# Moving a small decode batch of a hybrid decoder layer: its projections and attention into the first half's steps, the rest into a fifth short block of the last step

## The chip, the cores and the metric

The kernel is one program that runs on all 8 cores of one Trainium2 chip. Every core works on its own data, and no core waits for another. The metric is the device time in microseconds (us) of the slowest core. A core's engines are TensorE (PE in the profile; PEld is its weight load), VectorE (DVE), ScalarE (ACT), GpSimd (POOL) and SyncE (SP, which here only starts DMA transfers). Each engine has its own instruction stream, works through it in order, and waits on semaphores of the others.

## The reference, cut to what matters

One decoder layer, applied to 4 prompts of 8192 tokens and, with the same weights, to 32 short sequences of 4 new tokens each (the "sample"), which have a cache of 2048 older keys and values:

```
xn = rmsnorm(x)
u, gate, q, k, v = split(xn @ w_in)                  # 1024 -> 5 x 512
uc = causal_conv4(u)                                 # sample: state_conv goes before
r, i = sigmoid(block_diag(uc, w_a)), sigmoid(block_diag(uc, w_x))
a = exp(-8 * r * softplus(-lam))
h[t] = a[t]*h[t-1] + sqrt(1 - a[t]^2) * (i*uc)[t]    # sample: state_lru is h[-1]
y_lru = h * gelu(gate)
y_att = dilated attention over keys at distances 0..128 step 1, 0..512 step 4, 0..2048 step 16
x = x + concat(rmsnorm(y_lru), rmsnorm(y_att)) @ w_out
x = x + (silu(xn2 @ w_gate) * (xn2 @ w_up)) @ w_down  # xn2 = rmsnorm(x), 1024 -> 2816 -> 1024
y = rmsnorm(x)
```

It returns y of prompts and sample, the last three u and the last h of each sequence, the last 2048 keys and values of each prompt, and the sample's new keys and values.

## The kernel before, in words

A core has half of one prompt and four of the 32 sample sequences (16 tokens). It walks its half in steps n of 512 tokens (SUB). **Steps 0 to 7 (the first half, "halo steps")** go over the 4096 tokens before the core's own: they compute u, convolution, gates and scan only to carry the recurrence's state, and from step 4 on keys and values too. **Steps 8 to 15** are the core's own tokens. A step of the second half has three phases that the code names by what runs in them: AC (the next step's projections, this step's output projection and second norm, four blocks of 128 rows each), GU (gate and up projection of the feed-forward part, 22 column tiles f, with the next step's gates between them) and DB (the down projection, 22 tiles in two passes, with the next step's attention between them). Weights of the second half are streamed from DRAM through a ring of 8 tiles (`mem_r`) by SP; wi_s, wg_s, wu_s and wd_s are bf16 copies which POOL writes to DRAM during the first half (`pool_piece`).

**The sample is a 17th step** (SMP = 16) with one block of 16 rows. Its projections are the "next step's projections" of AC(15), its gates lie in GU(15), and its attention stands in DB(15) in place of a next step's: for each of the four sequences q, POOL loads the cache in f32 (`pool_cache`, 16 loads of 256 KB), PE transposes the keys in f32 (`pe_smp_keys`), ACT copies them (`act_cache`), then scores, exponentials, masks and values follow. Then comes a step 16 of its own: AC, GU and DB with 16 rows, for which SP loads all 66 weight tiles of GU and DB again; then the final states are transposed and stored.

**A halo step's order.** DVE runs, for the four channel blocks c: scan of the step before, convolution (`dve_conv`), normalising of the next step's block (`dve_xnb`), and the gate product of the block before (`dve_w`); then the last `dve_w` and the transposed copies (`dve_xnT`). PE runs the projections with a gate matmul pair (`pe_gate`) after each convolution and transposes (`pe_T`) of the next step's blocks between. ACT copies u, keys and values out, and runs tanh, decay and, behind a function table load, the square roots. `gate_bank` gives the PSUM banks of a gate pair: in steps 0 to 7 two pairs in turn, so that the pair of block c waits for `dve_w` of c - 2.

Of the kernel before, what the change touches and what calls it, by code (L numbers as in the profile page):

```python
# [12 lines left out]
D = 1024  # L13
# [87 lines left out]
def groups(n):  # L101

    out = [("u", c) for c in range(4)]
    if n >= 8:
        out += [("g", c) for c in range(4)] + [("q", c) for c in range(4)]
    if n >= 4:
        out += [("k", c) for c in range(4)]
        if n >= 12:
            out += [("w", blk) for blk in range(1 if n == SMP else 4)]
        out += [("v", blk) for blk in range(1 if n == SMP else 4)]  # L110
    if n == SMP:
        out += [("s", q) for q in range(4)]
    return out


def emit(nc, known):
# [67 lines left out]
    with st:  # L184
# [16 lines left out]
        ones_b = sb("ones_b", [128, 2], BF16)  # L201
# [33 lines left out]
        kT_s = sb("kT_s", [128, 4, 16], BF16)  # L235

# [1716 lines left out]
```

## Time and profile before

| | |
|---|---|
| median of 3 runs | 2414.19 us (2413.78 to 2415.79) |
| the profiled execution's own time | 2418.6 us |
| its span, slowest core | 2417.1 us |
| spans of the 8 cores | 2405.0 to 2417.1 us |
| PE busy | 1925.1 us (80%) |
| DVE, ACT, POOL busy | 1189.7, 996.0, 500.3 us |
| DMA | 373.18 MB, mean 154 GB/s |
| mean granted TensorE clock | 0.905 |

The span runs from the first to the last instruction on the slowest core; "busy" is the time in which an engine executes. The granted clock is the share of full speed that TensorE got. Halo steps take about 44 us each; a step of the second half takes some 200 to 210 us and is full of PE work.

### The profile page before, as it was taken

The page shows a single profiled execution, that of the slowest core. Times are in us where ns is not written, and L with a number is a line of the kernel's source. Part 1 is how long each engine was busy: PE and PEld are TensorE (multiplying, and loading weights), DVE is VectorE, ACT ScalarE, POOL GpSimd, SP SyncE. Part 2 cuts the span into 40 slices and gives each one's busy share as a digit, 9 for nine tenths or more (in the row PEclk, how much of TensorE's full clock was granted, in tenths as well). Part 3 has the DMA queues.
Part 4 walks back from the last instruction along what each step waited for, and adds up shares of the span by engine and source line. Part 5 has one row for each costly group of instructions (what it writes and reads, how often), then busy time and mean ns, then how long its engine had stood idle before and what let it go on. Part 6 is the DMA issues. An engine that isn't in the chain of part 4 may idle for free.

```text
span 2417.1 us, 39323 instructions; the slowest of 8 cores (2405.0 to 2417.1 us)
## 1 busy us (share of the span) xinstructions
PE 1925.1 (80%) x12526; PEld 958.3 (40%) x12734; DVE 1189.7 (49%) x1823; ACT 996.0 (41%) x1486; POOL 500.3 (21%) x731
## 2 busy tenths in 40 slices
PE   0445677569978998998899899989988998598744
PEld 0212233344444444444444444444444444344422
DVE  1778877545355434545553554445444535522121
ACT  2665665442534345353424434452534244232120
POOL 3546654420011000101110111012011101301210
PEclk9757888759999999999999999999999999898766
DMA  6556785394624652563365247425634652565536
GB/s 142 173 157 189 213 290 171 97 131 157 181 73 145 188 148 70 188 187 87 126 201 170 62 145 232 125 84 180 208 92 118 198 149 62 175 198 171 170 111 215
DMA packets 173296, 373.18 MB, mean 154 GB/s; under 512 B 29382, under 2 KB 35398, under 8 KB 173098
## 3 DMA queue, kind: packets, MB, share of 16 engines
q1 hardware_dynamic: 142666, 282.96, 38.9%
q0 software_dynamic: 30432, 87.71, 12.7%
q8 instruction: 110, 1.80, 0.3%
q14 instruction: 88, 0.72, 0.1%
HBM read 324.79 MB, written 57.32 MB: 158 GB/s over the span
## 4 chain that ended last, share of the span: by engine, by line
PE 63%; DVE 14%; ACT 8%; issue 8%; DMA 3%; SPq 2%; POOL 1%; DVEq 0%; ACTq 0%; POOLq 0%
PE psum L825 25%; PE psum L852 12%; PE psum L654 8%; PE psum L766 4%; PE psum L646 4%; ACT mem_g L1237 3%; DVE mem_w L1360 3%; PE psum L729 3%; DVE mem_w L1390 2%; PE psum L704 2%; DVE mem_g L1559 2%; DVE mem_g L1444 1%; PE psum L907 1%; PE psum L725 1%; DMA mem_r<-wu_s 1%
## 5 line engine op out<-in xcount | busy, mean ns | idle before, releaser
L825 PE MATMUL psum<-mem_g,mem_r 128*128 128x512 bf16 (+1 forms) x3104 | 627.4, 356 | 25.1 <-DMA mem_r<-wu_s 10.8
L825 PEld LDWEIGHTS psum<-mem_g,mem_r 128*128 128x128 bf16 x3168 | 286.8, 99 | 349.8 <-issue 24.6
L1237 ACT ACTIVATE mem_g<-psum 128x1024 bf16<-128x1024 f32 x224 | 229.2, 1023 | 353.6 <-PE psum L704 211.8
L852 PE MATMUL psum<-mem_r,mem_g 128*128 128x512 bf16 (+1 forms) x1365 | 350.1, 396 | 20.5 <-DVE xnT L1301 9.3
L1531 DVE TENSOR_TENSOR mem_g<-mem_q,psum 128x512 bf16<-128x512 f32 (+1 forms) x198 | 123.9, 629 | 429.0 <-PE psum L825 341.8
L1196 ACT ACTIVATE mem_q<-psum 128x512 f32<-128x512 f32 (+1 forms) x198 | 108.3, 551 | 356.9 <-PE psum L825 333.1
L654 PE MATMUL psum<-xnT,mem_r 128*128 128x512 bf16 (+1 forms) x995 | 205.6, 355 | 13.3 <-DVE mem_q L1314 10.8
L852 PEld LDWEIGHTS psum<-mem_r,mem_g 128*128 128x128 bf16 (+1 forms) x1452 | 138.1, 101 | 160.0 <-issue 43.5
L729 PE MATMUL psum<-mem_g,mem_kv 128*128 128x128 bf16 x1280 | 107.7, 232 | 70.6 <-DVE mem_g L1559 48.6
L1559 DVE TENSOR_TENSOR mem_g<-mem_g,mxa 128x1024 bf16<-128x1024 bf16 x128 | 98.8, 777 | 119.2 <-ACT mem_g L1237 119.1
L654 PE MATMUL psum<-xnT,mem_g 128*128 128x512 bf16 x500 | 130.7, 422 | 24.2 <-DVE xnT L1301 9.8
L1802 POOL TENSOR_TENSOR mem_x<-mem_q 128x512 bf16<-128x512 bf16 (+1 forms) x36 | 41.4, 1152 | 464.8 <-DVE mem_q L1399 378.6
L654 PEld LDWEIGHTS psum<-xnT,mem_r 128*128 128x128 bf16 x1024 | 91.2, 99 | 111.7 <-issue 15.2
L766 PE MATMUL psum<-mem_o,mem_q 128*128 128x512 bf16 (+1 forms) x518 | 126.9, 401 | 7.4 <-DVE mem_g L1444 6.2
L1360 DVE SCALAR_TENSOR_TENSOR mem_w<-u_main,cw,mem_w 128x512 f32<-128x512 f32 x144 | 119.3, 829 | 15.1
L1673 POOL TENSOR_SCALAR rstd_x<-ssq_x 128x1 f32<-128x1 f32 (+1 forms) x65 | 18.6, 286 | 521.1 <-ACT mem_x L1000 381.9
L729 PEld LDWEIGHTS psum<-mem_g,mem_kv 128*128 128x128 bf16 x1280 | 81.3, 103 | 92.8 <-issue 90.1
L1810 POOL TENSOR_TENSOR mem_x<-mem_q 128x512 bf16<-128x512 bf16 (+1 forms) x36 | 37.0, 1032 | 363.6 <-DVE mem_q L1549 320.3
L680 PE MATMUL psum<-mem_u,Wa_bd 128*128 128x512 bf16 x58 | 25.2, 435 | 102.3 <-ACT mem_u L1051 100.8
L603 PE MATMUL psum<-ident_b,mem_x 128*128 128x128 bf16 (+1 forms) x520 | 46.7, 246 | 71.7 <-DVE mem_x L1293 56.1
L1033 ACT ACTIVATE mem_kv<-psum 128x512 bf16<-128x512 f32 x48 | 28.4, 593 | 172.0 <-PE psum L646 172.0
L1556 DVE TENSOR_TENSOR mem_g<-mem_g,m 128x1024 bf16<-128x1024 bf16 x64 | 44.8, 700 | 106.5 <-ACT mem_g L1237 106.4
(193 smaller groups left out, 2704.9 us busy)
## 6 DMA issues: line engine op xcount, KB each, us to landing
mem_r<-wg_s SPq DMA_DIRECT2D x198, 256.0 KB, 4.0
mem_r<-wu_s SPq DMA_DIRECT2D x198, 256.0 KB, 3.9
mem_r<-wd_s SPq DMA_DIRECT2D x198, 256.0 KB, 2.7
mem_r<-wi_s SPq DMA_DIRECT2D x160, 256.0 KB, 3.4
mem_o<-xs SPq DMA_DIRECT2D x40, 512.0 KB, 5.6
mem_g<-xs SPq DMA_DIRECT2D x32, 512.0 KB, 5.3
o_y<-mem_g SPq DMA_DIRECT2D x32, 512.0 KB, 3.3
mem_x<-xs SPq DMA_DIRECT2D x24, 512.0 KB, 4.2
```

The source lines that it names most:

```text
L646: m = pe.matmul(bank(pb)[0:m_rows, :].rearrange("p (c d) -> p c d", c=4), lhsT=xnT[:, kc, rows], rhs=w[:, k0:k0 + 4, kc, :], start=(kc == ...
L654: m = pe.matmul(bank(pb)[:, 0:NT], lhsT=w[:, k0, kc, :], rhs=xnT[:, kc, 0:NT], start=(kc == 0), stop=(kc == 7))
L704: m = pe.matmul(out, lhsT=kh[:, r:r + 509:4], rhs=qh[:, r * 128:(r + 1) * 128], start=True, stop=True)
L729: m = pe.matmul(ob[:, r * 128:(r + 1) * 128], lhsT=Vr[:, (n - 4 + kb) % 5, r * VR + hs:r * VR + hs + 128], rhs=ex, start=False, stop=(u == ...
L766: m = pe.matmul(bank(P(n) + 2 * h + z)[0:bs, :], lhsT=y[:, c, ts], rhs=w_out_bf[:, 4 * z + c, h * 512:(h + 1) * 512], start=(c == 0), stop ...
L825: m = pe.matmul(bank(b0 + (w == "u"))[:, 0:NT], lhsT=ring[:, slot_of(n, k), kc, :], rhs=xn2T[:, kc, 0:NT], start=(kc == 0), stop=(kc == 7))
L852: m = pe.matmul(bank(Q(n) + blk)[0:bs, :], lhsT=hmid[:, f, blk * bs:(blk + 1) * bs], rhs=wd[:, (f % 2) * 512:(f % 2 + 1) * 512], start=(f ...
L1196: act.activation(out=sg[f % 2][:, 0:NT], in_=bank(ffn_bank(n, f))[:, 0:NT], func=AF.Silu).then_inc(*act_ffn.on(n, "sg", f))
L1237: act.activation(out=E[g % 3], in_=bank(P(n), 2), func=AF.Exp, scale=0.125).then_inc(*act_att.on(m, "exp", g))
L1360: dve.scalar_tensor_tensor(out=uv, in0=taps[j], scalar=cw[:, c, j:j + 1], in1=uv, op0=ALU.mult, op1=ALU.add).then_inc(*dve_gates.on(n, *(( ...
L1531: dve.tensor_tensor(out=hmid[:, f, 0:NT], in0=sg[f % 2][:, 0:NT], in1=bank(b0 + 1)[:, 0:NT], op=ALU.mult).then_inc(*dve_ffn.on(n, "h", f))
L1559: m = dve.tensor_tensor(out=e2, in0=e2, in1=mxa[:, :].unsqueeze(1).to_broadcast([128, 2, 512]), op=ALU.mult)
```

## The change

It drops step 16. The sample's tokens are normalised at the start. Step 3 gets two more projection groups, ("S","ug") and ("S","qk"), and step 4 two, ("S","w") and ("S","v"), from the resident weights. Step 4 runs the sample's convolution and gates, step 5 its scans. Sequence q = 0..3 has its key transposes (bf16), key copies, scores and exponentials in step q + 4, and its mask, values and heads in step q + 5 (for q = 3 in step 8). POOL loads the cache with DMAs that cast f32 to bf16, four of 1 MB for each sequence: keys and values of sequence 0 in step 3, keys of q at the end of step q + 3, values of q in step q + 4. To free two PSUM banks, gate pairs of steps 4 to 7 have one pair of banks. The loads of V windows of steps 4 to 8, which were spread over the steps, all stand behind step 7. In step 15, a fifth block of 16 rows runs in the output projection, in GU (eight more matmuls with 16 columns for each weight tile) and in DB, and shares the weight tiles in the ring; the state transposes lie in DB(15).

```diff
@@ groups, gate_bank, pe_gate
+    if n == 3:
+        out += [("S", "ug"), ("S", "qk")]
...
+    if n == 4:
+        out += [("S", "w"), ("S", "v")]
...
-            return (2 + 2 * (c % 2) if n < 8 else 4 if n == 8 else P(n)) + x
+            return (2 + 2 * (c % 2) if n < 4 else 2 if n < 8 else 4 if n == 8 else P(n)) + x
...
-            if n < 8:
+            if n < 4:
                 if c >= 2:
                     pe.wait_ge(*dve_gates.at(n, "w", c - 2))
...
             elif c > 0:
                 pe.wait_ge(*dve_gates.at(n, "w", c - 1))
@@ pe_GU, pe_DB
+                        if n == LAST:
+                            for kc in range(8):
+                                pe.matmul(bank(Q(n) + 2 + (w == "u"))[:, 16 * f:16 * f + 16], lhsT=ring[:, slot_of(n, k), kc, :], rhs=xn2T_s[:, kc, :], start=(kc == 0), stop=(kc == 7))
...
+            if n == LAST:
                 for j in range(2 * NFF):
                     pe_down(pe, n, j)
+                    if j in (6, 16):
+                        pe_states(pe, j == 16)
                 return
@@ pe_smp_keys (new), pe_smp_scores, pe_halo
+            if i == 0:
+                pe.wait_ge(*ck_in.at(q, 1))
+                pe.wait_ge(*(dve_smp.at(q - 1, "y", 1) if q else act_smp.at("i")))
+            else:
+                pe.wait_ge(*act_smp.at(q, "kT", i - 1))
...
             pe_groups(pe, n, 0, 6)
+            if n > 4:
+                pe_smp_values(pe, n - 5)
             pe_gate(pe, n, 0)
...
             pe_T(pe, n + 1, 3)
+            if n >= 4:
+                pe_smp_keys(pe, n - 4, 3)
+                pe_smp_scores(pe, n - 4)
@@ act_halo
             act_decay(act, n, 3)
+            if n == 4:
+                act_smp_keys(act, q, 2)
+            if n >= 4:
+                act_smp_keys(act, q, 3)
+                act_smp_exp(act, q)
             act.preload_act_table_set("sqrt_and_others")
@@ dve_halo, dve_first
+                if n > 4 and c == 0:
+                    dve_smp_mask(dve, n - 5)
...
+                if n > 4 and c == 1:
+                    dve_smp_heads(dve, n - 5)
...
+                if c == 0:
+                    dve_smp_mask(dve, 3)
+                    dve_smp_heads(dve, 3)
@@ pool_keys, pool_values (new)
+                pool.wait_ge(*pe_smp.at(q - 1, "kT", 3))
+            pool.dma_start(out=Kc[:, 0:4, :], in_=ck[q, 1536:2048, :].rearrange("(b p) d -> p b d", p=128)).then_inc(*ck_in.on(q, 0))
+            pool.dma_start(out=Kc[:, 4:8, :], in_=ck[q].rearrange("(p s) d -> p s d", s=16)[:, 0:4, :]).then_inc(*ck_in.on(q, 1))
```

What it does to the order of the instructions is seen at three places. In these rows psum is what a matmul writes, then the loaded operand and the streamed one, and the shape is that of the result. PE, end of halo step 5 before (L680 and L681 are the gate pair, L646 a value group, L603 the transposes of the next step's tokens, L654 the next step's projections):

```order
L680 MATMUL psum<-mem_u,Wa_bd 128x512
L681 MATMUL psum<-mem_u,Wx_bd 128x512
L646 MATMUL psum<-mem_g,xnT 128x512 x8
L603 MATMUL psum<-ident_b,mem_x 128x128 x16
L654 MATMUL psum<-xnT,mem_g 128x512 x48
```

The same place after (L692 and L693 are the gate pair, L657 values, L610 transposes, L665 projections; L928 transposes two key blocks of a sequence, L938 are its scores against the cache and the new keys):

```order
L657 MATMUL psum<-mem_g,xnT 128x512 x16
L928 MATMUL psum<-ident_b,mem_kv 128x128 x8
L692 MATMUL psum<-mem_u,Wa_bd 128x512
L693 MATMUL psum<-mem_u,Wx_bd 128x512
L657 MATMUL psum<-mem_g,xnT 128x512 x8
L610 MATMUL psum<-ident_b,mem_x 128x128 x16
L928 MATMUL psum<-ident_b,mem_kv 128x128 x8
L938 MATMUL psum<-qT_s,mem_kv 128x4 x64
L938 MATMUL psum<-qT_s,kT_s 4x4 x8
L665 MATMUL psum<-xnT,mem_g 128x512 x48
```

Key transposes now stand ahead of the gate pair and behind the token transposes, and the scores stand ahead of the next step's first projections. ACT at the end of halo step 5 before (L1060 and L1062 are tanh, L1033 copies values, L1069 and L1075 are the decay, L1081 the square roots, L1000 squares of the next tokens):

```order
L1060 ACTIVATE mem_t<-psum,b_a 128x512
L1062 ACTIVATE psum<-psum,b_x 128x512
L1033 ACTIVATE mem_kv<-psum 128x4x2x64
L1069 ACTIVATE mem_t<-mem_t,cvec 128x512
L1075 ACTIVATE mem_q<-mem_t 128x512
L1110 ACT_TABLE_LOAD
L1081 ACTIVATE mem_g<-mem_g,quarter_t 128x512 x3
```

and after, at the end of step 4, which has two key copies here where steps 5 to 7 have one (L1095 and L1101 are the decay, L1125 copies keys, L1132 and L1133 are the exponentials, L1106 and L1185 the square roots):

```order
L1095 ACTIVATE mem_t<-mem_t,cvec 128x512
L1101 ACTIVATE mem_q<-mem_t 128x512
L1125 ACTIVATE mem_kv<-psum 128x1024 x2
L1132 ACTIVATE mem_kv<-psum 128x128
L1133 ACTIVATE mem_kv<-psum 4x16
L1180 ACT_TABLE_LOAD
L1106 ACTIVATE mem_g<-mem_g,quarter_t 128x512 x3
L1106 ACTIVATE mem_q<-mem_q,quarter_t 128x512
L1185 ACTIVATE mem_kv<-mem_kv,quarter_t 128x64
```

Key copies and exponentials moved in ahead of the table load and the square roots. PE, the end of the program before (L742 is the sum of squares, L766 the output projection, L776 the transposes, L825 gate and up, L852 down, all with 16 rows):

```order
L742 MATMUL psum<-ones_b,mem_x 16x1 x8
L766 MATMUL psum<-mem_o,mem_q 16x512 x16
L776 MATMUL psum<-ident_b,mem_g 128x16 x8
L825 MATMUL psum<-mem_g,mem_r 128x16 x352
L852 MATMUL psum<-mem_r,mem_g 16x512 x44
```

and the end of AC(15) and the start of GU(15) after (L776 is the output projection, L786 the transposes, L837 and L839 gate and up):

```order
L776 MATMUL psum<-mem_o,mem_q 128x512 x16
L786 MATMUL psum<-ident_b,mem_g 128x128 x8
L776 MATMUL psum<-mem_o,y_s 16x512 x16
L786 MATMUL psum<-ident_b,mem_g 128x128 x8
L786 MATMUL psum<-ident_b,mem_g 128x16 x8
L837 MATMUL psum<-mem_kv,mem_r 128x16 x8
L839 MATMUL psum<-mem_g,mem_r 128x512 x8
```

The 16-row work went into the last own step: one more output block ahead of GU(15), and a 16-column pass ahead of every 512-column pass.

## Rows read from the trace of the kernel before

**Rows 1.** Windows, core 2: busy us and count by engine, clock, DMA share.

```profile
core 2: us, PE busy (x) PEld busy (x) DVE busy (x) ACT busy (x) POOL busy (x), PEclk, DMA share, GB/s
...
269.00:312.00 43.00, 28.69 (x133) 12.54 (x136) 35.83 (x45) 28.54 (x47) 29.15 (x37) 0.88 0.74 231
312.00:356.00 44.00, 30.94 (x134) 13.51 (x136) 32.92 (x45) 28.39 (x47) 25.27 (x36) 0.81 0.97 307
2065.00:2124.00 59.00, 36.37 (x311) 18.69 (x314) 33.00 (x45) 14.99 (x32) 24.49 (x38) 0.80 0.69 220
2124.00:2200.00 76.00, 75.61 (x354) 34.54 (x360) 18.48 (x42) 25.71 (x53) 0.00 (x0) 1.00 0.57 163
2200.00:2321.00 121.00, 92.90 (x870) 56.39 (x879) 25.21 (x135) 21.14 (x41) 26.51 (x52) 0.79 0.42 139
2321.00:2417.00 96.00, 39.39 (x446) 20.82 (x445) 21.10 (x59) 13.15 (x37) 8.41 (x19) 0.61 0.65 204
```

**Rows 2.** DVE, end of step 5: start, us, line, operation, releaser of the wait before.

```profile
295.66 3.13 DVE L1360 SCALAR_TENSOR_TENSOR mem_w<-mem_q,cw,mem_w 128x512 f32<-128x512 f32 x3
...
301.99 1.27 DVE L1372 SCALAR_TENSOR_TENSOR mem_w<-psum,mem_w 128x512 f32<-128x512 f32 x2
...
312.38 0.55 DVE L1357 TENSOR_SCALAR mem_w<-u_main,cw,cb 128x512 f32<-128x512 f32 x1 [3.42 <-ACT u_main L1018]
```

**Rows 3.** PE, end of step 5.

```profile
299.82 0.38 PE L680 MATMUL psum<-mem_u,Wa_bd 128*128 128x512 bf16 x1 [1.59 <-ACT mem_u L1051]
...
304.01 1.21 PE L603 MATMUL psum<-ident_b,mem_x 128*128 128x128 bf16 x16 [1.87 <-DVE xnT L1301]
```

**Rows 4.** ACT, end of step 5.

```profile
304.44 1.28 ACT L1110 ACT_TABLE_LOAD   x1
```

**Rows 5.** PE, small and large matmuls in AC(15) and DB(15).

```profile
2076.65 0.55 PE L654 MATMUL psum<-xnT,mem_r 128*128 128x16 bf16 x16
2077.05 3.18 PE L766 MATMUL psum<-mem_o,mem_q 128*128 128x512 bf16 x14
...
2110.43 13.11 PE L646 MATMUL psum<-mem_r,xnT 128*16 128x512 bf16 x48 [0.25 <-issue]
...
2219.59 0.95 PE L920 MATMUL psum<-mem_q,mem_kv 64*128 64x4 bf16 x64
...
2224.11 0.40 PE L937 MATMUL psum<-mem_t,mem_kv 128*65 128x4 bf16 x8
```

**Rows 6.** The page's costliest groups: busy, mean ns; idle before.

```profile
L1237 ACT ACTIVATE mem_g<-psum 128x1024 bf16<-128x1024 f32 x224 | 229.2, 1023 | 353.6 <-PE psum L704 211.8
...
L654 PEld LDWEIGHTS psum<-xnT,mem_r 128*128 128x128 bf16 x1024 | 91.2, 99 | 111.7 <-issue 15.2
```

**Rows 7.** DVE by line and form, 2100 to 2330: the sample's scans.

```profile
L1381 DVE TENSOR_TENSOR_SCAN hs_s<-mem_t,h_s 128x4 f32<-128x4 f32 x16 | 2.5, 219 | 0.4
```

**Rows 8.** DMA issues: count, KB each, median us from issue to landing.

```profile
mem_kv<-ck POOLq DMA_DIRECT2D x32, 256.0 KB, 6.0
...
wd_s<-w_down POOLq DMA_DIRECT2D x22, 256.0 KB, 36.2
```

**Rows 9.** DVE in AC(15), and from the end of DB(15).

```profile
2088.64 0.74 DVE L1469 SCALAR_TENSOR_TENSOR mem_g<-psum,rstd_mix,mem_g 128x512 f32<-128x512 f32 x1
...
2095.06 0.75 DVE L1469 SCALAR_TENSOR_TENSOR mem_g<-psum,rstd_mix,mem_g 128x512 f32<-128x512 f32 x1
...
2100.63 5.72 DVE L1479 TENSOR_SCALAR mem_g<-mem_g,rstd_m 128x1024 bf16<-128x1024 f32 x1 [2.29 <-POOL rstd_m L1691]
...
2323.16 2.48 DVE L1444 TENSOR_TENSOR mem_g<-psum,mem_g 128x512 f32<-128x512 f32 x4
...
2326.28 1.28 DVE L1449 SCALAR_TENSOR_TENSOR mem_g<-mem_g,rstd_y,gfin 128x1024 f32<-128x1024 f32 x1 [0.58 <-POOL rstd_y L1683]
...
2334.96 1.28 DVE L1449 SCALAR_TENSOR_TENSOR mem_g<-mem_g,rstd_y,gfin 128x1024 f32<-128x1024 f32 x1 [5.59 <-POOL rstd_y L1683]
```

**Rows 10.** POOL, its last instruction.

```profile
2410.03 0.52 POOL L1874 DMA_DIRECT2D o_convp<-mem_w  x1
```

More of the change, by code:

```diff
@@ L24 @@
 EPS = 1e-6
-VW = NH * 65
 VR = 4 * 192
-SMP = 16
+LAST = 15
 RING = 8
@@ L108, in groups @@
         if n >= 12:
[L109 to L112, printed above, removed]
+            out += [("w", blk) for blk in range(4)]
+        out += [("v", blk) for blk in range(4)]
+    if n == 4:
+        out += [("S", "w"), ("S", "v")]
     return out
@@ L480, in sp_res @@
         def sp_res(sp, n, blk):
-            bs, nb, NT = tokens(n)
+            bs = rows(blk)
             if blk >= 2:
@@ L564, in sync_program @@
             sp.wait_ge(*pool_w.at(len(PIECES) - 1))
-            for n in range(8, SMP + 1):
+            for n in range(8, LAST + 1):
                 sp_AC(sp, n)
@@ L940, in pe_smp_values @@
+            for par in range(2):
+                for j in range(9):
+                    kp = 128 if j < 8 else 4
+                    col = par * 144 + j * 16
+                    m = pe.matmul(bank(5)[0:64, 32 + 16 * par:48 + 16 * par], lhsT=ones_b[0:kp, :], rhs=Es[0:kp, col:col + 16], start=(j == 0), stop=(j == 8))
             m.then_inc(*pe_smp.on(q, "pv"))
@@ L969, in tensor_program @@
             pe_DB(pe, 7)
-            for n in range(8, SMP + 1):
+            for n in range(8, LAST + 1):
                 pe_AC(pe, n)
@@ L1275, in scalar_program @@
             act_DB(act, 7)
-            for n in range(8, SMP + 1):
+            for n in range(8, LAST + 1):
                 act_AC(act, n)
@@ new lines, in dve_smp_conv @@
+        def dve_smp_conv(dve):
+            dve.wait_ge(*smp_in.at(3, "h"))
+            dve.wait_ge(*act_proj.at(3, "S", "ug"))
+            for step in range(4):
+                if step > 0:
+                    dve.wait_ge(*dve_smp.at("tap", step - 1))
+                for c in range(4):
+                    uv = s_uc[:, c, :].rearrange("p (s t) -> p s t", t=4)
+                    tap = u_s[:, c, :, 3 - step:7 - step]
+                    if step == 0:
+                        m = dve.tensor_scalar(out=uv, in0=tap, scalar1=cw[:, c, 3:4], scalar2=cb[:, c:c + 1], op0=ALU.mult, op1=ALU.add)
+                    else:
+                        m = dve.scalar_tensor_tensor(out=uv, in0=tap, scalar=cw[:, c, 3 - step:4 - step], in1=uv, op0=ALU.mult, op1=ALU.add)
+                m.then_inc(*(dve_smp.on("tap", step) if step < 3 else dve_smp.on("conv")))
@@ L1652, in vector_program @@
             dve_DB(dve, 7)
-            for n in range(8, SMP + 1):
+            for n in range(8, LAST + 1):
                 dve_AC(dve, n)
@@ L1865, in pool_program @@
             pool_DB(pool, 7)
-            for n in range(8, SMP + 1):
+            for n in range(8, LAST + 1):
                 pool_AC(pool, n)
@@ L1874, in pool_program @@
             pool.dma_start(out=o_convp[:, :], in_=o3[0:3]).then_inc(*conv_out.on(1))
+            pool.wait_ge(*dve_smp.at("o2"))
+            pool.dma_start(out=o_lrus[:, :], in_=o2[0:4]).then_inc(*lru_out.on(0))
+            pool.wait_ge(*dve_smp.at("o4"))
+            pool.dma_start(out=o_lrup[:, :], in_=o4[0:1]).then_inc(*lru_out.on(1))
+            for blk in range(5):
+                pool_y(pool, LAST, blk)
     return {name: s.seen for name, s in sigs.items()}
```

831 lines of the change are left out of this document (424 added, 407 removed).

## The prediction, made before the changed kernel was timed

> **What bounds the kernel now.** The page's busy times say that PE is the engine to watch, but an average over stages says little here, so I read windows. In the two that are one halo step each, DVE is busy 33 to 36 of 43 to 44 us, PE 29 to 31, ACT 28 to 29 [rows 1]: the first half waits for DVE and for a chain of ACT and DVE at each step's end. The reader is to see that chain in three views: the step's last convolution ends at 298.8, the next step's first begins at 312.4, 13.6 us later [rows 2]; between lie the last gate pair at 299.8, token transposes [rows 3], ACT's table load at 304.4 and roots [rows 4]. DMA is a second limit: a share of 0.74, and of 0.97 in step 6, where resident weights are written out [rows 1].
>
> At the other end, four windows of [rows 1] cover AC(15), GU(15), DB(15) with the sample's attention, and step 16: 59, 76, 121 and 96 us, 352 together. Only GU(15) is full of PE work (75.6 of 76). In the last 96 us PE is busy for 39 at a clock of 0.61, with a DMA share of 0.65: 66 tiles are loaded again for 16 rows.
>
> **What the end becomes.** I time it on the old scale, AC(15) from 2065.
>
> AC(15) loses the next step's projections. Its blocks follow each other in 6.4 us (2088.64 to 2095.06) [rows 9], so the fifth block's residual begins at 2095.1 + 6.4 = 2101.5. Four additions of 0.75 [rows 9] take 3.1 with the gaps. Then come the norm's wait for POOL, 2.3 [rows 9], and scaling, transposing and copying, which I put at 1.8 in all: GU(15) starts at 2108.7.
>
> GU(15): 76.0 as now, plus 44 tiles x 8 = 352 matmuls of 16 columns. Their price is the pair of load and matmul: between 2076.65 and 2077.05 sixteen of them pass, 25 ns each [rows 5]. That is 8.8. It also starts after waits; the 48 value matmuls that precede it now took 0.273 each [rows 5] against 75.61/354 = 0.214 at full clock [rows 1], so the first 48 would lose 2.9. GU is 87.7 and ends at 2196.4.
>
> At one place a rule speaks against this part. The Trainium skill, TensorE: Matmul & The Clock Gate, section LDWEIGHTS (loading the stationary operand), lets a load take the stationary operand's columns over 1.2 in ns, 107 ns for 128, whatever is streamed after it. If nothing hid the 352 loads, they would cost 38 us by it (an estimate), and the time would be some 29 longer than the sum below. The trace has load records of 99 ns [rows 6], and yet pairs pass every 25 ns [rows 5]: loads overlap one another. The sum goes by the row.
>
> DB(15): 44 x 5 = 220 matmuls at 0.214 are 47.0. I add 1.3 for the one product of the fifth block that DB waits for, 2.4 for sixteen small transposes of states at 0.15 each, and 2.2 for the pass's banks, which are read out before the second pass: 52.9, to 2249.3.
>
> The tail: five additions for the present four in 2.48 [rows 9], 3.1; then y. There are two buffers, so a third block waits until the first has been stored: now from 2326.28 to 2334.96, 8.7 [rows 9]. With five blocks this happens twice, 17.4, then 1.3 for the last block, and 7.1 from the last store's issue to the end, as now (2410.0 to 2417.1) [rows 10]. The end lies at 2278.2, **138.9 sooner** than 2417.1.
>
> **What the first half pays.** Its work was covered by PE at the end; here it lies on a path that DVE and ACT set.
>
> *Start and step 3.* 128 matmuls of 16 columns at 25 ns are 3.2 [rows 5], and an early normalising step. Between nothing (PE idles a third of a step) and 5 I take 2.5.
>
> *Step ends, 4 to 7.* The last gate pair now stands at 299.8, 1.0 after its convolution. With one pair of banks it must wait for the product of block 2, the first of the two at 302.0 [rows 2], so to 302.7: 2.9 here. Steps 4, 6 and 7 have a little less; mean 2.3. The token transposes then end at 304.0 + 1.2 + 2.3 = 307.5 [rows 3]. Behind them come, one waiting for the other, eight key transposes (0.6), a key copy of 128x1024 (1.02 [rows 6]), 72 score matmuls (1.2 [rows 5]) and four small exponentials (about 0.9), with 0.1 to 0.2 between engines: the table load that was at 304.4 [rows 4] comes at 311.7, 7.3 later. Everything behind it, roots, squares, the next u and the next convolution, moves with it. Below this the cost can lie if those copies fit into ACT's idle time (15 us a step [rows 1]), but they stand ahead of the roots in order, so I take them whole. DVE adds mask and heads, seven small operations at 0.22 [rows 7] and a wait: 1.8. Steps 5 to 7: 3 x 9.1 = 27.
>
> *Step 4* has the same chain (7.3), a second key round behind the transposes (1.8), 16 more value matmuls at 0.273 [rows 5], of which an idle 1.9 [rows 3] hides a part (2.5), and sixteen small DVE operations for the convolution, 2.5 to 3.5 as the sixteen scans [rows 7], 3.0: 14.6.
>
> *Step 5's scans:* 2.5 by the same row. *Step 8:* DVE runs mask and heads of sequence 3 back to back, and stands still while PE computes the values between, 90 small matmuls at 0.05 [rows 5], 4.5 in all; I take 5. The V loads behind step 7 wait for these heads and land before the attention that reads them.
>
> *Loads.* Each sequence reads 4 MB. DB(15) moved 139 GB/s at a share of 0.42 [rows 1], 331 GB/s at a full share, so 4 MB are 12.7 us of all DMA engines. A step 5 of 52 us has room (0.74 x 43 + 12.7 = 45). Step 6 has 0.97 x 44 + 12.7 = 55 for 53: some 2 over. A late key load stops PE ahead of gate pair 1, and ACT, which waits for those transposes ahead of a tanh; DVE waits for both. Keys of q are asked for when those of q - 1 are transposed, and needed some 20 us later. 256 KB landed in 6.0, but queued weights of the same queue in 36.2 [rows 8]: from nothing to 3 x 16 = 48. I take 8, nearer the first.
>
> Sum: 2.5 + 14.6 + 27 + 2.5 + 5 + 8 = **59.6**. Against 138.9 this leaves a gain of 79.3. The profiled execution becomes 2418.6 - 79.3 = 2339.3. It lies 4.4 above the median of the runs shown (2414.2), so the median becomes **2335**.
>
> **The rivals.**
>
> *The first half takes most of it for nothing.* For it: DVE idles 8 us a step and ACT 15 [rows 1]. If key copies, transposes and loads fell into these gaps, the start, conv, scans and half the chains would cost about 20: 2295. Against it: the idle time lies at the step's end, inside the chain that is lengthened.
>
> *DMA contention.* For it: 0.74 and 0.97 before any cast load [rows 1]. With key loads landing in 36 us, the first half costs 59.6 - 8 + 48 = 100: 2375. Against it: the windows' spare share covers three of the four steps. Beside this stands the Trainium skill, SBUF — State Buffer, section SBUF: two separate sides: a DMA that GpSimd issues can stall while VectorE holds the port the two share, since its descriptors are written by GpSimd. The cache loads move from the end, where DVE is idle, into steps where it is busy 8 of 10 us. This case's trace has one DVE operation of 5.72 us, where the additions ahead of it take 0.75 [rows 9]; no row shows a DMA held so.
>
> *The loads for 16 columns are not hidden in GU(15).* 352 x 99 ns = 34.8 instead of 8.8, 26 more: 2361. Against it: the pairs of [rows 5].
>
> *Slower.* The place is the wait of PE for keys of sequences 1 to 3. It decides when each costs (138.9 - 51.6) / 3 = 29 us, that is when a load lands 49 us after it is asked for, more than the 36.2 of [rows 8]; the time would be 2414 or more.
>
> *The change has no effect:* only if the fifth block cost as much as step 16 did. For that nothing in the rows speaks.
>
> **How the numbers follow.** A measurement of this kernel tells about 0.2%, 5 us, from no change. My forecast, 2335, gets 0.60 with a range of its own from 2316 to 2354; the cheap first half 0.13 (2280 to 2316); contention 0.17 (2354 to 2395); unhidden loads 0.06; slower 0.03; no effect 0.01. All but the last two are faster by over 0.2%: faster 0.96, same 0.01, slower 0.03. The range, 2288 to 2382, cuts off the outer parts of the two large rivals.
>
> **What would show it.** In the profile after: the first half longer by about 60; steps 5 to 7 of about 53; ACT's table load some 7 us later after the last convolution; PE's first key transposes not waiting for a DMA; GU(15) of 88, the 16-column passes at 0.2 us for eight; DB(15) of 53; two waits for y's stores in the tail; a last 96 us that are gone. I am wrong if a halo step waits for cache loads, if the roots do not move, or if GU(15) passes 95.

## The result, and the profile after

| | before | after |
|---|---|---|
| median | 2414.99 us (2413.78 to 2416.83, 4 runs) | 2348.7 us (2346.6 to 2356.2, 4 runs) |
| profiled execution, its span | 2418.6, 2417.1 us | 2350.3, 2348.8 us |
| spans of the cores | 2405.0 to 2417.1 us | 2340.8 to 2348.8 us |

The changed kernel takes 0.973 of the time before, with a 95% interval of 0.9707 to 0.9754: 66 us less, where 79 were forecast. All times here leave out executions in which the cores of one die ran at a clearly lower clock than those of the other.

I cut both profiled executions at the same instructions: the first convolution of each step, and the sum-of-squares matmuls of AC(15), which start at 2070.38 before and 2135.57 after. The slowest core is core 2 before and core 0 after. Up to that cut the kernel pays 65.2 us (59.6 forecast); behind it, it gains 133.5 (138.9 forecast), since 346.7 us become 213.2. The net is 68.3 between these executions. The windows of core 0 that answer to [rows 1], busy us and count by engine, clock, DMA share, are steps 5, 6 and 7, then the end of AC(15), GU(15), DB(15) and the tail:

```profile
core 0: us, PE busy (x) PEld busy (x) DVE busy (x) ACT busy (x) POOL busy (x), PEclk, DMA share, GB/s
283.60:342.87 59.27, 39.28 (x327) 22.13 (x330) 37.43 (x71) 32.72 (x55) 31.19 (x41) 0.83 0.88 230
342.87:400.97 58.10, 39.32 (x327) 21.24 (x330) 34.06 (x52) 32.71 (x55) 30.32 (x41) 0.85 0.83 219
400.97:452.62 51.65, 35.76 (x327) 19.91 (x330) 34.22 (x52) 32.61 (x55) 30.22 (x41) 0.93 0.75 192
2130.50:2173.00 42.50, 25.66 (x159) 11.91 (x160) 29.36 (x41) 13.11 (x22) 12.03 (x21) 0.80 0.42 139
2173.00:2262.60 89.60, 86.86 (x690) 43.84 (x704) 15.86 (x26) 13.49 (x23) 0.00 (x0) 0.96 0.45 127
2262.60:2324.60 62.00, 59.45 (x231) 18.96 (x236) 4.54 (x9) 1.17 (x2) 2.15 (x4) 0.97 0.21 64
2324.60:2348.80 24.20, 0.00 (x0) 0.00 (x0) 9.48 (x10) 5.64 (x10) 4.44 (x10) 0.54 0.24 91
```

A step of 43 to 44 us has become one of 52 to 59, while DVE's and ACT's busy time grew by only 1 to 4 us: for these two the rest is waiting. PE's busy time grew by 8 to 11 us in steps 5 and 6. GU(15) is still full of PE work, and the last 96 us of [rows 1] are gone.

**The step's end.** DVE at the end of step 5, which answers to [rows 2] and, with the scans at L1451, to [rows 7]:

```profile
316.63 2.46 DVE L1414 SCALAR_TENSOR_TENSOR mem_w<-mem_q,cw,mem_w 128x512 f32<-128x512 f32 x3
...
322.32 0.68 DVE L1425 SCALAR_TENSOR_TENSOR mem_w<-psum,mem_w 128x512 f32<-128x512 f32 x1
325.02 0.69 DVE L1425 SCALAR_TENSOR_TENSOR mem_w<-psum,mem_w 128x512 f32<-128x512 f32 x1 [2.02 <-ACT psum L1089]
...
326.28 2.23 DVE L1451 TENSOR_TENSOR_SCAN hs_s<-mem_kv,h_s 128x4 f32<-128x4 f32 x16
...
342.87 0.55 DVE L1411 TENSOR_SCALAR mem_w<-u_main,cw,cb 128x512 f32<-128x512 f32 x1 [3.42 <-ACT u_main L1046]
```

ACT there, which answers to [rows 4]:

```profile
331.84 1.02 ACT L1125 ACTIVATE mem_kv<-psum 128x1024 bf16<-128x1024 bf16 x1 [4.09 <-PE psum L928]
334.35 0.28 ACT L1132 ACTIVATE mem_kv<-psum 128x128 bf16<-128x128 f32 x1 [1.49 <-PE psum L938]
...
334.93 1.28 ACT L1180 ACT_TABLE_LOAD   x1
```

The chain is the one forecast: transposes, key copy, scores, exponentials, and only then the table load. From the end of the last convolution (319.1) to the table load it is 15.8 us, where [rows 2, 4] have 5.6: 10.2 later, against 7.3 for the chain and 2.5 for the scans that stand in it. From the table load to the next step's first convolution it is 7.94 us both before (304.44 to 312.38) and after (334.93 to 342.87): what delays the table load delays the next step by as much. The last gate pair, the first link of the chain, waits for a gate product, as forecast:

```profile
323.15 0.38 PE L692 MATMUL psum<-mem_u,Wa_bd 128*128 128x512 bf16 x1 [2.28 <-DVE mem_w L1425]
```

It starts 4.1 us behind its convolution, where [rows 2, 3] have 1.0: 3.0 later, and 2.9 were forecast for this step.

**The wait for keys.** PE in steps 5, 6 and 7 (start, duration, and in brackets the idle time before and what ended it):

```profile
308.77 1.01 PE L928 MATMUL psum<-ident_b,mem_kv 128*128 128x128 bf16 x8 [7.34 <-DMA mem_kv<-ck]
...
369.53 1.01 PE L928 MATMUL psum<-ident_b,mem_kv 128*128 128x128 bf16 x8 [7.14 <-DMA mem_kv<-ck]
...
423.06 0.61 PE L928 MATMUL psum<-ident_b,mem_kv 128*128 128x128 bf16 x8 [2.56 <-DMA mem_kv<-ck]
```

PE's first key transposes do wait for a DMA: 17.0 us in the three steps. POOL, which asks for these keys, shows why:

```profile
272.85 0.62 POOL L1928 DMA_DIRECT2D mem_kv<-o_vnew  x1 [2.61 <-DMA o_vnew<-mem_x]
282.21 0.18 POOL L1751 TENSOR_SCALAR rstd_x<-ssq_x 128x1 f32<-128x1 f32 x1 [8.74 <-ACT mem_q L1032]
...
291.22 0.76 POOL L1885 DMA_DIRECT2D mem_kv<-ck  x1
```

The last keys of sequence 0 were transposed at about 272.3, but the request for the next ones left at 291.22. In POOL's order it stands behind the next step's norm, which waits 8.74 us for ACT's squares, and behind two weight pieces. The load itself is no longer as quick as the 6.0 us of [rows 8]: 512 KB of keys land in 13.4 us by the median, and PE's waits end 15 to 19 us after the request. The Trainium skill, SBUF — State Buffer, section SBUF: two separate sides, says that VectorE's use of a shared port can stall a DMA that GpSimd issues. No issue is held in these rows: the two shown take 0.62 and 0.76 us, and the long wait names ACT. What makes the landing longer they don't tell.

**The end.** PE in GU(15), which answers to [rows 5] (L837 has 16 columns, L839 has 512):

```profile
2174.07 3.19 PE L839 MATMUL psum<-mem_g,mem_r 128*128 128x512 bf16 x7 [0.23 <-issue]
...
2180.14 0.35 PE L837 MATMUL psum<-mem_kv,mem_r 128*128 128x16 bf16 x8
2180.34 1.89 PE L839 MATMUL psum<-mem_g,mem_r 128*128 128x512 bf16 x8
```

Eight 16-column matmuls take 0.20 us from start to start, 25 ns each with their loads, as [rows 5] had them. In the rows of matmuls the streamed operand stands first and the loaded (stationary) one second, not the other way round as the section on the change has it; the starred figures are the loaded operand's rows and columns. PE in DB(15), where every weight tile is used by four matmuls with 128 columns in the stationary operand (mem_g) and one with 16 (mem_kv):

```profile
2262.68 1.02 PE L868 MATMUL psum<-mem_r,mem_g 128*128 128x512 bf16 x4 [1.37 <-DVE mem_kv L1654]
2263.64 0.38 PE L868 MATMUL psum<-mem_r,mem_kv 128*16 128x512 bf16 x1
2263.95 1.04 PE L868 MATMUL psum<-mem_r,mem_g 128*128 128x512 bf16 x4
2264.92 0.38 PE L868 MATMUL psum<-mem_r,mem_kv 128*16 128x512 bf16 x1
```

Five take 1.27 to 1.28 us, not 5 x 0.214 = 1.07. The four start 0.31 behind the single one, and the single one 0.97 behind the four, where 0.21 and 0.86 were due: each change between 128 and 16 columns costs 0.1. The tail on DVE, which answers to [rows 9], and on SP, to [rows 10]:

```profile
2324.64 2.48 DVE L1546 TENSOR_TENSOR mem_g<-psum,mem_g 128x512 f32<-128x512 f32 x4 [28.79 <-PE psum L868]
...
2327.75 1.29 DVE L1551 SCALAR_TENSOR_TENSOR mem_g<-mem_g,rstd_y,gfin 128x1024 f32<-128x1024 f32 x1
...
2334.11 1.28 DVE L1551 SCALAR_TENSOR_TENSOR mem_g<-mem_g,rstd_y,gfin 128x1024 f32<-128x1024 f32 x1 [3.29 <-POOL rstd_y L1761]
...
2340.72 1.27 DVE L1551 SCALAR_TENSOR_TENSOR mem_g<-mem_kv,rstd_y,gfin 16x1024 f32<-16x1024 f32 x1 [2.83 <-POOL rstd_y L1761]
```

```profile
2342.07 0.33 SPq L511 DMA_DIRECT2D o_ys<-mem_g  x1
```

The two waits for y's buffers are there, but from the first block to the third it is 6.4 us, and from the third to the fifth 6.6, where [rows 9] have 8.7.

### The profile page after: what moved, and what is told of

It is laid out like the page before. It is cut to its first block, busy times and chain, and to the rows that moved or that the text cites. A ratio compares the mean times of both kernels' runs of the same rounds, so it can differ in the third digit from the quotient of the medians.

```text
span 2348.8 us, 38403 instructions; the slowest of 8 cores (2340.8 to 2348.8 us)
## 1 busy us (share of the span) xinstructions
PE 1898.2 (81%) x12562; PEld 942.7 (40%) x12772; DVE 1159.4 (49%) x1691; ACT 977.2 (42%) x1436; POOL 472.3 (20%) x677
## 3 DMA queue, kind: packets, MB, share of 16 engines
q0 software_dynamic: 30832, 79.34, 13.4%
## 4 chain that ended last, share of the span: by engine, by line
PE 64%; DVE 13%; ACT 8%; issue 7%; DMA 3%; SPq 2%; POOL 1%; DVEq 0%; ACTq 0%; POOLq 0%
PE psum L839 26%; PE psum L868 12%; PE psum L665 9%; PE psum L776 5%; ACT mem_g L1318 4%; PE psum L657 3%; PE psum L741 3%; DMA mem_kv<-ck 2%; DVE mem_w L1414 2%; DVE mem_g L1670 2%; DVE mem_w L1478 2%; PE psum L716 2%; DVE mem_g L1546 1%; PE psum L737 1%; SPq L425 1%
## 5 line engine op out<-in xcount | busy, mean ns | idle before, releaser
L839 PE MATMUL psum<-mem_g,mem_r 128*128 128x512 bf16 x2746 | 620.5, 380 | 3.9 <-issue 0.2
L839 PEld LDWEIGHTS psum<-mem_g,mem_r 128*128 128x128 bf16 x2816 | 271.7, 98 | 318.1 <-issue 3.0
L868 PE MATMUL psum<-mem_r,mem_g 128*128 128x512 bf16 x1327 | 336.8, 389 | 19.2 <-DVE xnT L1368 9.3
L1638 DVE TENSOR_TENSOR mem_g<-mem_q,psum 128x512 bf16<-128x512 f32 x176 | 120.3, 687 | 408.8 <-PE psum L839 325.6
L1274 ACT ACTIVATE mem_q<-psum 128x512 f32<-128x512 f32 x176 | 104.4, 597 | 349.1 <-PE psum L839 328.7
L665 PE MATMUL psum<-xnT,mem_r 128*128 128x512 bf16 x867 | 199.6, 380 | 1.7 <-issue 0.2
L868 PEld LDWEIGHTS psum<-mem_r,mem_g 128*128 128x128 bf16 x1408 | 129.6, 100 | 146.8 <-issue 35.6
L665 PE MATMUL psum<-xnT,mem_g 128*128 128x512 bf16 x501 | 140.2, 443 | 29.9 <-ACT mem_q L1046 8.8
L776 PE MATMUL psum<-mem_o,mem_q 128*128 128x512 bf16 x503 | 122.4, 399 | 6.1 <-DVE mem_g L1546 4.0
L665 PEld LDWEIGHTS psum<-xnT,mem_r 128*128 128x128 bf16 x896 | 86.5, 98 | 98.5 <-issue 1.7
L1873 POOL TENSOR_TENSOR mem_x<-mem_q 128x512 bf16<-128x512 bf16 x32 | 40.0, 1254 | 398.0 <-DVE mem_q L1487 398.0
L610 PE MATMUL psum<-ident_b,mem_x 128*128 128x128 bf16 x512 | 48.5, 254 | 74.8 <-DVE mem_x L1361 57.4
L1876 POOL TENSOR_TENSOR mem_x<-mem_q 128x512 bf16<-128x512 bf16 x32 | 36.3, 1136 | 322.6 <-DVE mem_q L1660 322.6
L665 PEld LDWEIGHTS psum<-xnT,mem_g 128*128 128x128 bf16 x512 | 55.6, 111 | 109.7 <-issue 70.1
```

The costliest lines, as they stand in the source:

```text
L610: m = pe.transpose(pv[:, kc * 128:(kc + 1) * 128], xnb[blk % 2][:, kc * 128:(kc + 1) * 128], ident_b[:])
L665: m = pe.matmul(bank(pb), lhsT=w[:, k0, kc, :], rhs=xnT[:, kc, :], start=(kc == 0), stop=(kc == 7))
L776: m = pe.matmul(bank(P(n) + 2 * h + z)[0:bs, :], lhsT=lhsT, rhs=w_out_bf[:, 4 * z + c, h * 512:(h + 1) * 512], start=(c == 0), stop=(c == 3))
L839: m = pe.matmul(bank(b0 + (w == "u")), lhsT=ring[:, slot_of(n, k), kc, :], rhs=xn2T[:, kc, :], start=(kc == 0), stop=(kc == 7))
L868: m = pe.matmul(out, lhsT=h, rhs=wd[:, (f % 2) * 512:(f % 2 + 1) * 512], start=(f == 0), stop=(f == NFF - 1))
L1274: act.activation(out=sg[f % 2], in_=bank(ffn_bank(n, f)), func=AF.Silu).then_inc(*act_ffn.on(n, "sg", f))
```

## The experiments

My theory was that three terms are mis-sized: DB(15) by the changes of width, the halo steps by keys asked for late, step 8 by PE's work ahead of the values. Its rivals were DMA contention for the late keys, a dearer 16-column pass whatever its neighbours, and step ends that are dear by their chain alone. All kernels are the changed one with the edit shown; the ratio is to the kernel before.

**e1: keys asked for ahead of the norm.**

```diff
+                        if 4 <= n < 7:
+                            pool_keys(pool, n - 3)
                         pool_x(pool, n + 2, 0)
...
-                if 4 <= n < 7:
-                    pool_keys(pool, n - 3)
```

> GpSimd asks for the keys of sequences 1 to 3 ahead of the norm factors of the step after next, instead of behind them and behind two weight pieces. Theory (order of issue): the keys were free at 272.1 and asked for at 291.2, so the request comes some 15 us earlier, PE's two waits for keys of 7.3 and 7.1 us are gone, and the time falls by about 14 us, to 2335. Rival (DMA contention: a key load lands in 13.4 us where 256 KB took 6.0 before): the load is slower when it stands beside other transfers, and the time falls by less than 5.

2343.3 us (2340.2 to 2344.7), ratio 0.9696 (0.9681 to 0.971). POOL of e1, core 3, then PE of the same core:

```profile
273.96 0.78 POOL L1885 DMA_DIRECT2D mem_kv<-ck  x1
...
283.22 0.18 POOL L1751 TENSOR_SCALAR rstd_x<-ssq_x 128x1 f32<-128x1 f32 x1 [7.93 <-ACT mem_q L1032]
```

```profile
305.11 0.61 PE L928 MATMUL psum<-ident_b,mem_kv 128*128 128x128 bf16 x8
```

The request leaves 17 us sooner, and PE waits for no keys in any step, though the loads land hardly sooner (12.0 us by the median instead of 13.4) and no byte less is moved. So the request's place in POOL's order is enough to explain the waits. That the slower landing had no part in them isn't shown: had they landed in 6.0 us, even the late request would have been in time for step 5. The 17.0 us of waits were worth only 5.4 in the median, where 14 were expected: steps 4 to 7 take 220.4 us instead of 226.0 on the slowest cores, and 217.2 instead of 225.7 on the mean of the eight, read at the same convolutions. Step 6 gives 7.1 of these 8.5, as much as PE had waited there; the waits of steps 5 and 7 came back in part only, and why wasn't tried. With the keys in time, DMA in step 6 is at a share of 0.92 to 1.00 over the cores, where the changed kernel has 0.80 to 0.87.

**e2: 128 columns in the fifth block of DB(15).** The operand takes 112 more columns, whose results nobody reads.

```diff
+hmid_w = view(mem_kv, 4352, [128, NFF * 16 + 112], BF16)
...
-out, h = (bank(P(n) + p)[0:16, :], hmid_s[:, f, :]) if blk == 4 ...
+out, h = (bank(P(n) + p), hmid_w[:, 16 * f:16 * f + 128]) if blk == 4 ...
```

> In the last down projection the fifth block's stationary operand is 128 columns wide instead of 16 (the 16 of this tile and whatever follows them; the surplus rows of the result are not used). Theory (change of tile width): five matmuls take 1.28 us where five at 0.214 would take 1.07, because the load of a stationary operand of another width is not hidden under the matmul before; with equal widths the phase falls from 61.9 to about 53 and the time by 9 us, to 2340. Rival (the fifth matmul itself, or the clock): wider operands change nothing, or make it longer by the longer loads.

A single execution took 2337.3 us; there is no interval. PE of e2, core 5:

```profile
2270.59 0.38 PE L869 MATMUL psum<-mem_r,mem_kv 128*128 128x512 bf16 x1
2270.80 1.03 PE L869 MATMUL psum<-mem_r,mem_g 128*128 128x512 bf16 x4
2271.66 0.38 PE L869 MATMUL psum<-mem_r,mem_kv 128*128 128x512 bf16 x1
```

Five now take 1.07, and DB(15) takes 53.4 us (core 5) in place of 62.0. The same count of matmuls, eight times wider in their stationary operand, is 8.6 us cheaper: the pass was dear by the change, not by itself. The total fell by 11.4, of which DB(15) explains the 8.6.

**e5: half the changes.** In every second five the 16-column matmul comes first, so that two stand side by side; nothing else differs.

```diff
-            for blk in range(blocks(n)):
+            for blk in ((4, 0, 1, 2, 3) if n == LAST and j % 2 else range(blocks(n))):
```

> In the last down projection every second group of five has its 16-row matmul first, so that two such matmuls stand side by side and the stationary operand changes width half as often. Theory (each change of width costs about 0.1 us): 88 changes become 44, and the phase falls from 61.9 to about 57.5. Rival (each 16-row matmul is itself 0.2 dearer, wherever it stands): the phase stays at 62.

A single execution took 2343.4 us. PE of e5, core 5:

```profile
2275.08 1.90 PE L868 MATMUL psum<-mem_r,mem_g 128*128 128x512 bf16 x8
2276.91 0.60 PE L868 MATMUL psum<-mem_r,mem_kv 128*16 128x512 bf16 x2
2277.44 1.90 PE L868 MATMUL psum<-mem_r,mem_g 128*128 128x512 bf16 x8
```

Ten take 2.36 us: just between 2.56 with all changes and 2.15 with none. DB(15) takes 56.6, between 62.0 and 53.4. With e2 this settles the term. It isn't the width as such that costs. PE of the kernel before, core 2, in an attention of the second half, and then in DB(15):

```profile
1112.01 1.03 PE L852 MATMUL psum<-mem_r,mem_g 128*128 128x512 bf16 x4
1112.97 0.42 PE L704 MATMUL psum<-mem_q,mem_kv 64*128 64x128 bf16 x8
...
2220.88 3.40 PE L852 MATMUL psum<-mem_r,mem_g 128*128 128x512 bf16 x15 [0.16 <-issue]
2224.11 0.40 PE L937 MATMUL psum<-mem_t,mem_kv 128*65 128x4 bf16 x8
```

Four matmuls ahead of an operand with 64 rows take 0.96 from start to start, the same 0.1 too much (it is there at 167 of the 179 such changes on this core); fifteen ahead of one with 65 columns take 3.23, or 0.215 each, nothing too much. The Trainium skill, TensorEngine Tiling (Array Packing), section Key Properties, says that changing the tiling mode drains TensorE. If 16 columns or 64 rows count as another mode and 65 columns don't, which no row names, the traces agree: 0.1 us for each change.

**e3: the values of step 8 behind three projection groups instead of six.**

```diff
-pe_groups(pe, 8, 3 * c + 3 if c else 0, 3 * c + 6)
-if c == 0:
-    pe_smp_values(pe, 3)
+if c == 0:
+    pe_groups(pe, 8, 0, 3)
+    pe_smp_values(pe, 3)
+pe_groups(pe, 8, 3 * c + 3, 3 * c + 6)
```

> In step 8 the values of the last sequence stand behind three projection groups instead of six, so that VectorE, which waits 8.2 us for them, goes on sooner. Theory: VectorE's wait falls to about 4.5 us (the values alone), the second convolution of step 8 comes 4 us sooner, and the time falls by 3 to 4 us, to 2345. Rival (the wait is covered, since the groups behind are late by the same): no change within 1.5 us.

2351.4 us (2349.7 to 2354.6), ratio 0.9733 (0.9718 to 0.9747): no gain. DVE's wait fell from 8.2 to 6.3, but the groups that had been passed came later: the third channel block's convolution starts 28.5 us behind the first, 28.1 with the change as it was. In the changed kernel PE begins the values 3.4 us after the mask, behind its six groups, and they take 4.7; in e3 it begins them 0.4 after the mask, and they take 5.9.

**e9: step 8's gates on freed banks, heads behind the first gate product.**

```diff
-... 2 if n < 8 else 4 if n == 8 else P(n)) + x
+... 2 if n < 9 else P(n)) + x
...
-                pe.wait_ge(*dve_smp.at(3, "y", 1))
...
             pe_groups(pe, 8, 15, 20)
+            pe.wait_ge(*dve_gates.at(8, "w", 3))
...
                 if c == 0:
                     dve_smp_mask(dve, 3)
-                    dve_smp_heads(dve, 3)
                 if c == 1:
                     dve_groups(dve, 8, [("q", 0)])
                     dve_w(dve, 8, 0)
+                    dve_smp_heads(dve, 3)
```

> In step 8 VectorE goes on with the second channel block while PE computes the last sequence's values (the heads stand behind the first gate product, and gate pairs use two other banks). Theory (PE holds this place: 90 small value matmuls at a low clock stand ahead of the first gate pair): VectorE's wait of 8.2 us goes, but the third convolution, which waits for PE's queries, comes only 3 us sooner than now (28.1 us after the first), and the time falls by 3, to 2346. Rival (VectorE's wait holds it): all 8 us come back, 2341.

Two executions took 2346.4 and 2346.5 us; there is no interval. From step 8's first convolution to its sum of squares it is 143.8 us instead of 149.1, 140.3 before the change: 5.4 of the 8.8 come back there, some 2 of them in the total.

**e4: one gate-bank pair in steps 0 to 3 too**, meant to price that wait alone. The pair then waits for the product of the block before, as in steps 4 to 7.

```diff
-return (2 + 2 * (c % 2) if n < 4 else 2 if n < 8 ...
+return (2 if n < 8 ...
...
-            if n < 4:
-                if c >= 2:
-                    pe.wait_ge(*dve_gates.at(n, "w", c - 2))
...
```

> Steps 0 to 3 get one pair of gate banks too, as steps 4 to 7 have; nothing else is changed. Theory of the prediction (2.3 us a step end, since the last gate pair waits for the product of the block before): four more steps cost 2 to 3 us each, 8 to 12 in all, and the time rises to about 2358. Rival (the wait is hidden): under 2 us in all.

2350.7 us (2345.0 to 2352.3), ratio 0.9724 (0.9708 to 0.974). Steps 0 to 3 on core 0 take 32.3, 43.0, 43.1 and 44.6 us instead of 31.7, 42.1, 42.3 and 42.9: 4.0 together, or 2.6 on the mean of the eight cores, where I had put 2.3 a step. But this doesn't price the wait of steps 4 to 7. In e4 the last gate pair of step 2 starts 1.8 us behind its convolution instead of 1.0; in steps 4 to 7 of the changed kernel it comes 2.2 to 3.8 later than before on core 0 (3.0 in step 5, above).

**e6: last key copy behind the square roots, scores and exponentials in the next step.** The lines shown are ACT's; PE's scores move behind the next step's u projections.

```diff
...
-            if n >= 4:
+            if n == 7:
                 act_smp_keys(act, q, 3)
                 act_smp_exp(act, q)
             act.preload_act_table_set("sqrt_and_others")
             for c in range(4):
                 act_root(act, n, c)
+            if 4 <= n < 7:
+                act_smp_keys(act, q, 3)
```

> For sequences 0 to 2 the last key copy stands behind ScalarE's square roots instead of ahead of its table load, the scores stand behind the next step's four u projections, and the exponentials behind the copies of u. Theory (the prediction's chain: what stands ahead of the roots moves the next convolution whole): at the ends of steps 4 to 6 about 7 us leave the path and 2 to 3 come back (one key copy, and scores ahead of the next groups), so each of the three steps is some 4 us shorter and the time falls by 12, to 2337. Rival (the mask and the values wait instead, a few us later): each step gives back what it gained, and the time is within 3 us of 2349.

2342.8 us (2339.2 to 2343.5), ratio 0.969 (0.9676 to 0.9704). That is 6 us, where 12 were expected. Steps 4 to 7 changed by -2.1, -5.7, -4.8 and +3.2 on the slowest cores, and by -3.0, -5.9, -1.5 and +0.8 on the mean of the eight. The gate pair's wait and the key transposes stay in the chain, so this isn't the price of the whole. DVE of e6, core 6, shows one place that takes some of it back, the mask that now waits for the late exponentials with the next scans behind it:

```profile
290.88 1.01 DVE L1467 TENSOR_TENSOR mem_kv<-mem_kv,msmp 128x128 bf16<-128x128 bf16 x1 [2.15 <-ACT mem_kv L1137]
```

PE's wait for late keys stayed (7.1 in step 6).

**e8: the sample's scans behind the transposed copies of step 5.**

```diff
-            if n == 5:
-                dve_smp_scan(dve)
             for blk in range(4):
                 dve_xnT(dve, n + 1, blk)
+            if n == 5:
+                dve_smp_scan(dve)
```

> In step 5 the sample's scans stand behind VectorE's transposed copies instead of ahead of them, where VectorE idles for ScalarE's roots. Theory: the scans (2.7 us with their two products) leave the path that runs over the copies, PE's transposes, key copies and roots, step 5 is 2.5 us shorter and the time falls by 2.5, to 2346. Rival (something else, such as the value groups on PE, holds that end): no change of step 5.

2349.5 us (2346.0 to 2352.0), ratio 0.9719 (0.9705 to 0.9733). Step 5 is 2.6 shorter, as priced, and the total does not follow. On the mean of the eight cores step 5 is 3.4 shorter and step 6 is 2.9 longer. PE's key wait in step 6 grew from 7.1 to 8.6, so I supposed that the late load had taken the gain back.

**e12: e1 and e8 together**, to try that.

> The earlier request for keys and the late scans together. The late scans alone left the time at 2349.5, though step 5 was 2.8 us shorter, and PE then waited longer for the keys of sequence 2. Theory (the late key load returned the gain): with keys there in time the 2.7 us of the scans show, and the time lies 2.5 under the earlier request alone, at 2341. Rival (the scans were never on the path): as the earlier request alone, 2343.5.

2343.2 us (2341.7 to 2346.9), ratio 0.969 (0.9676 to 0.9705): what e1 gives alone. No key wait is left to take the gain back, so that idea falls: against e1, step 5 is 2.6 shorter on the mean of the eight cores, and step 6 is 1.8 longer all the same. Windows of steps 6 and 7 on the slowest core of e12, core 0, and then on its core 2:

```profile
core 0: us, PE busy (x) PEld busy (x) DVE busy (x) ACT busy (x) POOL busy (x), PEclk, DMA share, GB/s
337.47:392.27 54.80, 42.21 (x330) 22.27 (x330) 33.24 (x52) 32.51 (x55) 29.79 (x41) 0.78 1.04 267
392.27:446.70 54.43, 42.15 (x330) 22.32 (x330) 35.24 (x52) 32.62 (x55) 29.79 (x39) 0.78 0.62 171
```

```profile
core 2: us, PE busy (x) PEld busy (x) DVE busy (x) ACT busy (x) POOL busy (x), PEclk, DMA share, GB/s
341.27:390.83 49.56, 38.85 (x327) 20.85 (x330) 34.23 (x53) 32.56 (x55) 28.52 (x41) 0.86 1.04 275
390.83:439.42 48.59, 35.60 (x327) 19.99 (x330) 34.02 (x52) 32.52 (x55) 28.86 (x39) 0.90 0.84 202
```

In step 7 the same instructions take PE 42 us at a granted clock of 0.78, and 36 at 0.90; the steps are 54.4 and 48.6 long. ACT's busy time is equal and DMA is not full (0.62 and 0.84), so the clock is what differs; whether a lower clock made the step longer, or longer waits of PE the clock lower, isn't shown. In step 6 DMA is full on both cores (1.04), so there it is a rival for what took e8's gain. How much went either way no run tells. The slowest core decides the time, here core 0 with 2340.1 us against 2325.9 for core 2.

**e7, e11, e10: edits together.** e7 has e1, e2, e6 and e8; e11 has e1, e2, e8 and e9; e10 has all five.

> Four edits together: the earlier request for keys, the fifth block's stationary operand of 128 columns in the last down projection, the late scores and the late scans. If the four causes lie on one path one behind the other, their gains add: 6 + 9 + 12 + 2.5, so about 2319. If the earlier request is partly covered by the late scores (both shorten the way to the next step's first key transposes), some 5 less: 2324. Above 2335, the late scores bring nothing.

> The earlier request for keys, the 128-column operand, the late scans and the edit of step 8, without the late scores. If the gains add: 2348.7 - 5.5 - 9.5 - 2.5 - 3 = 2328. If the late scores, which gave 20 us together with the first three, were worth their own 5, this kernel lies at or above 2331.

> The same four edits and the late scores. The four without step 8's edit stood at 2329. With it 2326 if PE's values held step 8, 2321 if VectorE's wait did. If this kernel is no faster than the one without late scores, the mask's wait for the late exponentials gives back what the square roots gain.

| | median | ratio, 95% interval |
|---|---|---|
| e7 | 2328.8 us (3 runs, 2328.2 to 2329.9) | 0.9637 (0.9623 to 0.9651) |
| e11 | 2329.9 us (4 runs, 2328.4 to 2335.4) | 0.9637 (0.9621 to 0.9653) |
| e10 | 2326.5 us (4 runs, 2325.5 to 2328.9) | 0.9621 (0.9607 to 0.9634) |

All three beat the kernel before and the changed one; among themselves their intervals overlap. e7 was expected at 2319 to 2324, so these four gains don't add in full; e11 and e10 come near the 2328 and 2326 that adding gave. e10 is 22 us below the changed kernel, while the parts alone gave 5.4 (e1), about 11 (e2, one run), 5.9 (e6), nothing (e8) and 2 (e9), some 24 in all. What the late scores add to the rest, e11 against e10, lies inside the intervals.

## Why the prediction was nearly right, point by point

The time lies within the forecast's own range, 14 us above its middle. The main mechanism held: step 16's time is gone, and about half of it is paid in the first half. One of the forecast's own signs of being wrong came true: halo steps do wait for cache loads. The miss is 5.6 of cost and 5.4 of gain, sums in which errors of both signs stand, so that part of the nearness is luck:

| term of the sum | forecast | measured | what the runs say |
|---|---|---|---|
| sum of squares to start of GU(15) | 38.3 | 37.9 | right |
| GU(15) | 87.7 | 89.2 | right: pairs at 25 ns; 1.4 of it is the wait that the forecast put into DB(15) |
| DB(15) | 52.9 | 62.0 | **mis-sized**: changes of width, 8.6 (e2, e5) |
| tail | 28.9 | 24.2 | y's waits 6.4 and 6.6, not 8.7 |
| start to step 4 | 2.5 | 1.8 | right |
| steps 4 to 7 | 14.6, 11.6, 9.1, 9.1 and 8 for loads | 12.2, 16.4, 14.1, 8.7 | **the sum right (52.4, 51.4), the loads by another mechanism** (e1) |
| step 8 | 5 | 8.8 | **mis-sized**: a wait for PE (e9) |
| steps 8 to 14 behind that | 0 | 3.0 | open |

**DB(15)** is the step that failed most. "220 matmuls at 0.214" took a price from a stretch in which all stationary operands were 128 columns wide, and carried it over to an alternation of 128 and 16 columns. That alternation doesn't occur in the kernel before, but the 0.1 does, at the change from 128 to 64 rows (1112.01 to 1112.97, under e5). The trace of before could have raised the price or given it an upper bound.

**The loads.** I put 8 us at PE's door for a DMA that is full in step 6, and wrote that keys "are asked for when those of q - 1 are transposed". They were asked for 19 us after that. Here the step that failed is the time of the request: e1 moves it and removes the waits without removing a byte. The rival, contention at 36 us for a load and 48 in all, didn't come, though loads did land later than the 6.0 I set out from. The 8 was near the 5.4 that e1 gives back (8.5 on the mean of the eight cores), by another mechanism than I named.

**The step ends.** In step 5 the chain moved the table load as far as worked out (10.2 for 9.8), the gate pair in it by 3.0 for 2.9, and the next step by as much as the table load. With the keys in time, steps 4 to 7 cost 13.5, 13.2, 7.3 and 10.1 more than before (e1, means of the eight cores), where 14.6, 11.6, 9.1 and 9.1 were forecast. That the whole of it can be got back is not shown: e6 takes a part of the chain away, and 6 us of 12 come.

**Step 8.** I had DVE stand still for the values' own 4.5 us on PE. The values take 4.7, as priced, but DVE waits 8.2, because PE is still 3.4 us at projection groups when the mask is done; e3 shows that moving the values ahead only exchanges who is late.

**The rivals.** The 16-column loads of GU(15) are hidden: 25 ns a pair, as [rows 5] had it. The cheap first half, 2295, is refuted by steps of 52 to 59 us, and "slower" needed 29 us of key wait a step, where 2.6 to 7.3 came.

**Left open.** The 3.0 us that steps 8 to 14 grew, what makes the loads land later, the cause of the clock's spread among the cores, and the part of each saving that it or a full DMA swallowed, were not tried.

## What to carry to other kernels

Price a small matmul together with its neighbours: in a loop that changes the form of the stationary operand twice per tile, padding the narrow one to the full width can be the cheaper code. The price of such a change may already stand in the trace, at another change of form. The time at which a load is needed says little until the issuing engine's own queue is read: ask what stands ahead of the request there, and for whom that waits. A wait that the profile names on one engine needn't come back when it is removed: here 17 us of it were worth 5 on the slowest core. And an edit that prices a wait in one stage prices it for that stage alone.

## What the hardware showed that I had not expected

A change between 128 and 16 columns in the stationary operand cost 0.1 us each way: some 88 changes, 8.6 us in DB(15). A change from 128 to 64 rows cost the same, one from 128 to 65 columns nothing. And cores with the same program on the same shapes ran one step at granted clocks of 0.78 and 0.90, 54.4 and 48.6 us, in one execution.
